# Mixer A's convolution blocks built before the mixers and passed through DRAM; its convolution from step 4, mixer C from step 11 in 16 places

### What is the reference?

```python
def trunk_layer(x, mod, s0, rows, lb, p):
    h = rmsnorm(x, p["norm_mix_g"]) * (1 + sc_m) + sh_m
    mix, s_final = token_mixers(h, s0, rows, lb, p)
    x = x + g_m * mix
    h = rmsnorm(x, p["norm_ffn_g"]) * (1 + sc_f) + sh_f
    x = x + g_f * swiglu(h, p["ffn_w13"], p["ffn_w2"])
    return x, s_final

def token_mixers(h, s0, rows, lb, p):
    z = h @ p["w_in"]
    ...
    # A: depthwise convolution of width 31, layer norm, silu
    u = a_val * jax.nn.sigmoid(a_gate)
    u = along_grid(lambda t: depthwise_conv(t, p["conv_a_w"]), u, rows, vertical=False) + p["conv_a_b"]
    y_a = jax.nn.silu(layernorm(u, p["ln_a_g"], p["ln_a_b"])) @ p["w_out_a"]
    # B: gated linear recurrence in both directions
    y_b, s_final = hgrn2_branch(q, f_fw, f_bw, i_in, g_out, s0, lb, p["hgrn_norm_g"], p["w_out_b"])
    # C: short gated convolution of width 3
    u = along_grid(lambda t: depthwise_conv(t, p["conv_c_w"]), c_c * c_x, rows, vertical=True)
    y_c = (c_b * u) @ p["w_out_c"]
    ...
```

### What does the change do?

All 32 weight blocks of a layer are built before that layer's convolution and stored to DRAM (`wg_d`, 6 MB a layer). In layer 0 VectorE builds them, in steps -2 to 2; those of layer 1 are built by GpSimd during layer 0's feed-forward network. Two buffers carry a block from its build to its store. The convolution loads a whole unit's blocks (768 KB) into one of three buffers by SyncE's queue. The units of mixer A stand at two of the three places of steps 4 to 7, not at every second place of steps 6 to 10; each later part of mixer A moves forward with them (normalisation from step 9, its way through DRAM issued at state store 19 and not 25, silu at step 11 and not 14). Mixer C has 16 places from step 11. Weight loads are moved accordingly, and the last norm's output buffers are 12, not 16.

```diff
-NY = 16
+NY = 12
-A_AT, C_AT = 3, 41
+A_AT, C_AT = 3, 33
-A_HALO = {5: 1, 9: 0}
-A_TAB, A_CONV, A_LN, A_TN, A_SILU = 12, 15, 32, 33, 39
-NWG = 5
-MODS = [(b, s) for b, s in zip(range(4, 12), (3, 5, 7, 9, 10, 12, 13, 15))]
+A_HALO = {4: 1, 8: 0}
+A_CONV = {9 + 3 * (v // 2) + v % 2: v for v in range(8)}
+A_SUMS = {n + 1 + v % 2: v for n, v in A_CONV.items()}
+A_STAT = {n + 2 + v % 2: v for n, v in A_CONV.items()}
+A_LN, A_TN, A_SILU = 22, 24, 31
+WG_BUF = (0, 1, 2, 1, 2, 1, 2, 1)
+WG_AT = {9: (3,), 11: (4, 5), 13: (6, 7)}
+MODS = list(zip(range(4, 12), ((3, 0), (4, 1), (5, 2), (7, 0), (10, 0), (11, 1), (12, 2), (14, 0))))
...
+def build_place(s, i):
+    n = 3 * (s + 2) + i
+    return range(3 * n, 3 * n + 3) if n < 6 else range(2 * n + 6, 2 * n + 8) if n < 13 else ()
...
 def pe_a_conv(K, l, v):
     pe.wait_ge(S[f"uld{1 if v < 4 else 0}"], (l, 15))
+    pe.wait_ge(S[f"wld{WG_BUF[v]}"], (l, v))
+    wt = K.wgb[WG_BUF[v]]
...
-        pe.wait_ge(S["wgp" if w % 2 == 0 else "wgd"], (l, w))
...
-                i = pe.e.matmul(out, lhsT=K.wg[w % NWG][:, (wh * 3 + d) * 128:(wh * 3 + d) * 128 + 128],
+                i = pe.e.matmul(out, lhsT=wt[:, q * 768 + (wh * 3 + d) * 128:q * 768 + (wh * 3 + d) * 128 + 128],
...
-C_IN = {0: (0, 0), 1: (0, 1), 2: (0, 2), 3: (0, 3), 5: (1, 0), 6: (1, 1), 7: (1, 2), 8: (1, 3)}
-C_OUT = {2: [(0, 0)], 3: [(0, 1)], 4: [(0, 2), (0, 3)], 7: [(1, 0)], 8: [(1, 1)], 9: [(1, 2), (1, 3)]}
+C_IN = {8 * ch + o: (ch, g) for ch in range(2) for g, o in enumerate((0, 1, 3, 5))}
+C_OUT = {8 * ch + o: [(ch, g)] for ch in range(2) for g, o in enumerate((2, 4, 6, 7))}
...
-def a_build(K, eng, sig, l, w):
+def a_build(K, eng, l, w):
...
-    eng.wait_ge(S["zav"], (l, 7))
-    if w >= NWG:
-        eng.wait_ge(S["cmm"], (l, w - NWG))
-    eng.e.tensor_tensor(out=K.wg[w % NWG][:]...
+    if w >= 2:
+        eng.wait_ge(S[f"wst{w % 2}"], (l, w - 2))
+    eng.e.tensor_tensor(out=K.wg[l][w % 2][:]...
...
 def dve_fill(K, l, s, i):
...
+    if l == 0:
+        if (s, i) == (-2, 0):
+            a_tables(K, K.dve, l)
+        for w in build_place(s, i):
+            a_build(K, K.dve, l, w)
...
 def pool_program(K):
...
+                if l + 1 < L and hf == 0 and jj >= 5:
+                    if jj == 5:
+                        h_ready(K, gp, (l, "f"), 3)
+                        a_tables(K, gp, l + 1)
+                    for w in range(3 * (jj - 5), 3 * (jj - 5) + 3):
+                        a_build(K, gp, l + 1, w)
+                if l + 1 < L and hf == 1 and jj < 7:
+                    for w in range(18 + 2 * jj, 18 + 2 * jj + 2):
+                        a_build(K, gp, l + 1, w)
...
+def sp_wg_out(K, l):
+    for w in range(32):
+        sp.wait_ge(S["wg"], (l, w))
+        v, q = divmod(w, 4)
+        sp.e.dma_start(out=K.wg_d[l, v, :, q * 768:q * 768 + 768], in_=K.wg[l][w % 2][:]).then_inc(*S[f"wst{w % 2}"].up((l, w)))
+
+def sp_wg_in(K, l, v):
+    for i in range(2):
+        sp.wait_ge(S[f"wst{i}"], (l, 30 + i))
+    if v == 0:
+        diag_free(K, sp, l)
+    elif v == 1:
+        sp.wait_ge(S["zav"], (l, 7))
+    elif v == 2:
+        sp.wait_ge(S["ust0"], l)
+        sp.wait_ge(S["ust1"], l)
+    else:
+        sp.wait_ge(S["cmm"], (l, 4 * (v - 2) + 3))
+    sp.e.dma_start(out=K.wgb[WG_BUF[v]][:], in_=K.wg_d[l, v]).then_inc(*S[f"wld{WG_BUF[v]}"].up((l, v)))
...
 def sp_program(K):
...
+            if l == 0 and q == 0:
+                sp_wg_out(K, l)
...
-                if U in (5, 7):
-                    sp_a_in(K, l, 1 if U == 5 else 0)
-                if U == 25:
+                if U == 1:
+                    sp_wg_in(K, l, 0)
+                elif U == 5:
+                    sp_a_in(K, l, 1)
+                elif U == 7:
+                    sp_wg_in(K, l, 1)
+                    sp_a_in(K, l, 0)
+                    sp_wg_in(K, l, 2)
+                elif U in WG_AT:
+                    for v in WG_AT[U]:
+                        sp_wg_in(K, l, v)
+                elif U == 19:
                     sp_a_out(K, l)
```

More of the change, by code:

```diff
@@ L211 @@
            "osq", "osum", "oln", "orec", "pg", "osilu", "of", "ob",
-           "zag", "asig", "zav", "au", "auhi", "aulo", "apad", "halo", "tabh", "tabl", "wgp", "wgd", "cmm", "aev",
+           "zag", "asig", "zav", "au", "auhi", "aulo", "apad", "halo", "tabh", "tabl", "wg", "cmm", "aev",
            "accb", "sq2", "acq", "asum", "amean", "avar0", "avar", "aln", "ars", "at0", "at1", "ua",
@@ L231, in a_slot @@
     return 3 * s + i - A_AT
-def a_unit(n, at):
-    v, r = divmod(n - at, 2)
-    return v if 0 <= v < 8 and r == 0 else None
+def build_place(s, i):
+    n = 3 * (s + 2) + i
+    return range(3 * n, 3 * n + 3) if n < 6 else range(2 * n + 6, 2 * n + 8) if n < 13 else ()
 def a_group(v, q):
@@ L246, in c_place @@
     n = 3 * s + i - C_AT
-    return n if 0 <= n < 10 else None
+    return n if 0 <= n < 16 else None
 def mod_place(l, s, i):
-    return [(l, b) for b, at in MODS if at == s] if i == 0 else []
+    return [(l, b) for b, at in MODS if at == (s, i)]
 def f_mods(l):
@@ L264, in ring_order @@
                 (("mod", l, 4), 1, "modmm", (l, 4)), (("mod", l, 5), 1, "modmm", (l, 5)), (("mod", l, 6), 1, "modmm", (l, 6)),
-                (("mod", l, 7), 1, "modmm", (l, 7)), (("mod", l, 8), 0, "modmm", (l, 8)), (("mod", l, 9), 3, "modmm", (l, 9)),
+                (("mod", l, 7), 1, "modmm", (l, 7)), (("mod", l, 8), 0, "modmm", (l, 8)), (("mod", l, 9), 0, "modmm", (l, 9)),
                 (("CCX", l), 1, "zcx", (l, 1, 3)), (("mod", l, 10), 0, "modmm", (l, 10)), (("CBD", l), 3, "zd", (l, 1, 3)),
@@ L374, in write_program @@
     K.ub_d = nc.dram_tensor("ub", [2, 128, 6144], BF16, kind="Internal").ap()
+    K.wg_d = nc.dram_tensor("wg", [L, 8, 128, 3072], BF16, kind="Internal").ap()
     K.tb_d = nc.dram_tensor("tb", [2, 128, 2048], F32, kind="Internal").ap()
@@ L379, in write_program @@
               "stst0", "stst1", "stst2", "stst3", "wc", "wd",
-              "ust0", "ust1", "uld0", "uld1", "tabd",
+              "ust0", "ust1", "uld0", "uld1", "tabd", "wst0", "wst1", "wld0", "wld1", "wld2",
               *(f"w{i}" for i in range(4)), *(f"y{i}" for i in range(NY))):
@@ L407, in write_program @@
     A.cur = outs - 8192
-    K.wg = [A.tile(f"wg{i}", [128, 768], BF16) for i in range(NWG)]
-    assert A.cur <= outs
+    K.wgb = [None, A.tile("wgb1", [128, 3072], BF16)]
+    A.cur = outs
+    K.wgb[0] = A.tile("wgb0", [128, 3072], BF16)
     A.cur = outs
@@ L428, in write_program @@
     K.ug = [A.tile(f"ug{i}", [128, GT]) for i in range(2)]
+    A.cur = diag + 12288
+    K.wg = [[A.tile(f"wg0{i}", [128, 768], BF16) for i in range(2)]]
+    A.cur = diag + 2048
+    K.tab = [A.tile("tab0", [128, 32, 2, 48], BF16)]
+    A.cur = outs
+    tabf1 = A.tile("tabf1", [128, 1536])
+    K.tab.append(A.tile("tab1", [128, 32, 2, 48], BF16))
+    K.wg.append([A.tile(f"wg1{i}", [128, 768], BF16) for i in range(2)])
+    assert A.cur <= ffa, (A.cur, ffa)
     A.cur = diag
@@ L449, in write_program @@
     K.keys = [A.tile(f"keys{i}", [128, 4, 640], BF16) for i in range(2)]
+    A.cur = r1 + 14336
+    K.tabf = [A.tile("tabf0", [128, 1536]), tabf1]
+    A.cur = r1 + 32768
     assert A.cur <= xb, (A.cur, xb)
@@ L471, in write_program @@
     A.cur = mix
-    K.tabf = A.tile("tabf", [128, 1536])
-    A.cur = mix
     K.acc = A.tile("acc", [128, 32, 128])
-    K.tab = A.tile("tab", [128, 32, 2, 48], BF16)
+    K.wgb.append(A.tile("wgb2", [128, 3072], BF16))
     K.accb = A.tile("accb", [128, 4, 2, 128], BF16)
@@ L646, in norm_free @@
     S = K.S
+    if tag[-1] == "m" and tag[0]:
+        for i in range(2):
+            eng.wait_ge(S[f"wst{i}"], (tag[0], 30 + i))
     if tag[-1] == "f":
@@ L1019, in pe_fill @@
         pe_a_proj(K, l, n)
[L1020 to L1025, removed]
+    if n in A_STAT:
+        pe_a_stat(K, l, A_STAT[n])
+    if n in A_CONV:
+        pe_a_conv(K, l, A_CONV[n])
     n = c_place(s, i)
@@ L1279, in act_fill @@
         act_a_sig(K, l, n)
[L1280 to L1285, removed]
+    if n in A_SUMS:
+        act_a_sums(K, l, A_SUMS[n])
     if n == A_LN + 1:
@@ L1318, in act_step @@
         act.wait_ge(S["scan"], (l, a))
+        if l == 0:
+            act.wait_ge(S["tabl"], l)
         if a >= 2:
@@ L1492, in a_build, with a_tables @@
     eng.wait_ge(S["tabh"], l)
-    eng.wait_ge(S["zav"], (l, 7))
-    if w >= NWG:
-        eng.wait_ge(S["cmm"], (l, w - NWG))
-    eng.e.tensor_tensor(out=K.wg[w % NWG][:].rearrange("p (a b c) -> p a b c", b=8, c=16), in0=apx(K.tab[:, 16 * ch + gi, 0, 0:1], [[16, 6], [0, 8], [1, 16]]),
-                        in1=apx(K.chan[:, 0:1], [[0, 6], [1, 8], [0, 16]]), op=ALU.mult).then_inc(*S[sig].up((l, w)))
+    if w >= 2:
+        eng.wait_ge(S[f"wst{w % 2}"], (l, w - 2))
+    eng.e.tensor_tensor(out=K.wg[l][w % 2][:].rearrange("p (a b c) -> p a b c", b=8, c=16), in0=apx(K.tab[l][:, 16 * ch + gi, 0, 0:1], [[16, 6], [0, 8], [1, 16]]),
```

(46 more changed lines are left out.)

### What does the profiler show before the change?

The page is one execution under the profiler, slowest core; times in us unless marked ns, Lnnn a source line. Parts: engine busy times, 40 slices in busy tenths (PEclk is TensorE's granted clock), DMA queues, the critical chain, the costliest instruction groups (busy, mean ns, idle before and its releaser), DMA issues.

```text
span 2581.5 us, 35743 instructions; the slowest of 8 cores (2565.0 to 2581.5 us)
## 1 busy us (share of the span) xinstructions
PE 2171.2 (84%) x12400; PEld 1017.9 (39%) x12400; DVE 1198.7 (46%) x1592; ACT 766.6 (30%) x1123; POOL 843.9 (33%) x849
## 2 busy tenths in 40 slices
PE   1575666788999899999987666688799989999998
PEld 0233432333444344444434343233344434444443
DVE  1447864676335422312264687557733452232226
ACT  1555543322222311011145554332222241101111
POOL 2446541276443300000143564116744330000012
PEclk9787878999999999999998887899999999999999
DMA  9216252213112243122261624232311312211213
GB/s 212 62 43 124 54 107 52 39 33 98 33 34 82 42 74 70 25 41 43 60 156 20 140 46 87 68 54 39 98 29 25 95 20 47 49 30 33 45 34 131
DMA packets 63840, 166.09 MB, mean 64 GB/s; under 512 B 31280, under 2 KB 40240, under 8 KB 53936
## 3 DMA queue, kind: packets, MB, share of 16 engines
q0 software_dynamic: 18544, 95.82, 21.2%
q1 hardware_dynamic: 45120, 67.98, 8.9%
HBM read 230.24 MB, written 29.36 MB: 101 GB/s over the span
## 4 chain that ended last, share of the span: by engine, by line
PE 67%; DVE 14%; issue 8%; DMA 4%; ACT 4%; POOL 3%; SPq 1%; DVEq 1%; ACTq 0%; POOLq 0%
PE ps L783 44%; PE ps L1166 12%; PE ps L1124 4%; PE ps L1106 3%; DMA wp<-wt 2%; DVE wk L1743 2%; PE ps L680 1%; PE ps L978 1%; DVE PT L1662 1%; DVE ntmp L762 1%; PE ps L862 1%; DMA tncm<-tb 1%; SPq L2124 1%; DVE wg L1496 1%; DVE em L1646 1%
## 5 line engine op out<-in xcount | busy, mean ns | idle before, releaser
L783 PE MATMUL ps<-h,wp 128*128 128x512 bf16 x6272 | 1477.9, 391 | 177.0 <-DVE qt L1674 42.6
L783 PEld LDWEIGHTS ps<-h,wp 128*128 128x128 bf16 x6272 | 618.1, 100 | 963.2 <-issue 292.8
L1894 DVE TENSOR_TENSOR act<-ps,sil 128x512 bf16<-128x512 f32 x176 | 121.4, 692 | 482.6 <-PE ps L783 473.3
L602 POOL DMA_DIRECT2D wp<-wt x120 | 66.2, 552 | 837.1 <-PE ps L783 621.2
L1166 PE MATMUL ps<-act,wp 128*128 128x512 bf16 x1408 | 305.5, 379 | 4.1 <-DVE act L1894 4.1
L1428 ACT ACTIVATE sil<-ps 128x512 f32<-128x512 f32 x176 | 104.6, 597 | 643.1 <-PE ps L783 643.1
L1416 ACT ACTIVATE sg<-ps 128x512 f32<-128x512 f32 x256 | 152.9, 597 | 439.0 <-PE ps L783 310.4
L1832 DVE SCALAR_TENSOR_TENSOR x<-ps,mod,x 128x512 f32<-128x512 f32 x192 | 144.2, 751 | 241.8 <-PE ps L1166 194.4
L1166 PEld LDWEIGHTS ps<-act,wp 128*128 128x128 bf16 x1408 | 137.5, 98 | 171.1 <-issue 5.9
L1812 POOL TENSOR_TENSOR mt<-mt,pr 128x512 f32<-128x512 f32 x96 | 138.0, 1438 | 161.9 <-DVE pr L1787 161.1
L1787 DVE TENSOR_TENSOR pr<-ps,sg 128x512 f32<-128x512 f32 x128 | 88.3, 690 | 142.4 <-ACT sg L1416 76.1
(11 more groups left out here) (146 smaller groups left out, 2162.8 us busy)
## 6 DMA issues: line engine op xcount, KB each, us to landing
wp<-wt POOLq DMA_DIRECT2D x52, 1024.0 KB, 9.2
wp<-wt POOLq DMA_DIRECT2D x48, 512.0 KB, 5.1
x<-xT SPq DMA_DIRECT2D x8, 2048.0 KB, 17.9
wp<-wt POOLq DMA_DIRECT2D x16, 704.0 KB, 6.5
xs<-x SPq DMA_DIRECT2D x4, 2048.0 KB, 6.9
x<-xs SPq DMA_DIRECT2D x4, 2048.0 KB, 12.6
yT<-yb SPq DMA_DIRECT2D x32, 256.0 KB, 2.7
ub<-stg SPq DMA_DIRECT2D x4, 1536.0 KB, 5.2
```

The costliest lines, as they stand in the source:

```text
L783: i = K.pe.e.matmul(K.ps[bank][:], lhsT=wt[:, off + kc * step:off + kc * step + 128], rhs=K.h[:, kc, GS[g]], start=(kc == 0), stop=(kc == ...
L1894: dve.e.tensor_tensor(out=K.ffa[:, jj, GS[g]], in0=K.ps[2 * (u % 2) + 1][:], in1=K.sil[u % 2][:], op=ALU.mult).then_inc(*S["fact"].up((l, ...
```

### How fast was the old version?

| | |
|---|---|
| time, median of 3 (us) | 2585.18 (2584.78 to 2754.26) |
| profiled execution, its own time (us) | 2582.51 |
| its span on the slowest core (us) | 2581.5 (cores 2565.0 to 2581.5) |
| granted TensorE clock, mean of the cores | 0.940 to 0.943 |
| busy: PE / DVE / ACT / POOL | 84% / 46% / 30% / 33% |
| the chain that ended last: PE / DVE / issue / DMA / ACT / POOL | 67% / 14% / 8% / 4% / 4% / 3% |
| HBM read / written (MB) | 230.24 / 29.36 |

### Faster or slower?

The kernel now needs 2.1% more time.

| | before | changed |
|---|---|---|
| time (us) | 2584.74 to 2585.18 | 2638.59, 2639.68 |
| ratio, 95% interval | | 1.0207 [1.0184, 1.0230] |
| span of the profiled run, slowest core (us) | 2581.5 | 2638.6 |
| granted TensorE clock, mean of the cores | 0.940 to 0.943 | 0.925 to 0.929 |
| busy PE / DVE / ACT / POOL | 84 / 46 / 30 / 33% | 82 / 45 / 29 / 32% |

The kernel became 54 us slower, 2.1%.

A forecast was written before the change was run, and what follows sets the result against it. In the mixers no engine is full and the chain of waits sets step length. Terms -24 - 20 - 12 + 12 + 10 = -34 us, about -42 with the clock, gave 2543 us, 2508 to 2585 in 8 of 10 cases.

The forecast's parts named there:

- 12 us charged for layer 0's builds: Layer 0's first steps: all 32 builds (30 us) move to VectorE, busy only 6 of 20 us there; 12 us added.
- strongest way to the other side: Store waits delay layer 0's norms 30 us, unit 2 waits 20 us per layer: about 2600 us; slower given 0.07.
- 5 us a layer for a convolution close behind its transfers: Convolution from step 4, behind mixer A's first way through DRAM: waits beyond what shorter steps hold, 5 us added per layer.
- up to 15 us: Convolution's unit 2, its blocks queued behind mixer A's first DRAM transfers: a wait of up to 15 us.
- the hidden way of mixer A: Mixer A's second way through DRAM, between normalisation and silu, runs under steps 10 and 11: 12 us less per layer.
- the builds taken out of the steps: Convolution steps: builds leave the chain, two units in each of four steps, not eight over five: 10 us less per layer.
- mixer C spread out: Mixer C's VectorE work spread over more steps: 6 us less per layer.
- Layer 1's builds under the feed-forward network cost nothing: Layer 1's builds, placed under the feed-forward network, were charged nothing.
- A clock nearer full in shorter pauses: Shorter pauses bring the clock nearer full, taking the forecast change from -34 to about -42 us.

### Why was the prediction wrong?

The prediction was 2543 us, 2508 to 2585, with faster, no change and slower at 0.37, 0.56 and 0.07; measured were 2639 us, 2.1% slower (ratio 1.0207 [1.0184, 1.0230]). The main cause is the building of layer 0's 32 weight blocks on VectorE in the first steps: with the table, the builds and their stores of layer 0 left out the changed kernel took 2591.05 us, 48 of the 54 us less.

- **The failed step: 12 us charged for layer 0's builds.** It was argued from VectorE being busy only 6 of 20 us there. That idle time is not free. The first steps are one chain through squares, statistics, norm and projection, and VectorE carries out its work in a fixed order, so a wait ahead of the norm delays every engine: at 80 to 100 us TensorE was busy 1.4 us, where it was 11 us before. The runs give 48 us (46 by the ratios of the runs to the kernel before). About 21 are waits on stores: the kernel took 2618.38 us when builds 2 to 23 did not wait for one. About 23 are the builds themselves: it took 2595.0 us when they were also cut to 16 of their 768 columns, which took 24 us off VectorE's busy time. The last 4, not clear of noise, are the table, its split (7.0 us on VectorE) and the stores. The split stood nowhere in the sum. The prediction named the store waits as its strongest way to the other side and priced them at 30 us of delay. They came, at about 20 us, with the builds' own time beside them, and the time went beyond the 2600 us given for that way; slower had been given a chance of 0.07, far too small.
- **The wait for a store had no price of its own.** A 192 KB store took 2.8 us at the median, but the first two took 16.4 and 15.2 us, while x and weights were still loading with the DMA engines full (share 1.02 at 60 to 80 us).
- **5 us a layer for a convolution close behind its transfers: 26 us a layer in the trace** (25.9 and 26.5 us between steps 3 and 5). The convolution's unit 2 waits 12.2 and 11.0 us for its weight blocks, and the "up to 15 us" held for it. What was missed is a load of modulation weights wanted one step earlier: TensorE waits 15.1 us for it in layer 0 and 16.3 in layer 1, and with it alongside the store of the convolution's input takes 13.0 us, not 5.1. With this load issued ahead of GpSimd's border work the kernel took 2617.95 us, 21 less (though the load then ran beside the gathers of the convolution's input for unit 0, a new wait of 7.8 us). With unit 2's blocks issued ahead of the gathers it took 2622.31 us, 17 less. By the ratios these are 18 and 13 us, each alone and in both layers together.
- **The gains were real but smaller.** Forecast were 56 us in all from the hidden way of mixer A, the builds taken out of the steps, and mixer C spread out. From step 5 on the traces show 24.6 us in layer 0 and 16.4 in layer 1, 41 in all; what was gained in steps 4 and 5 is hidden in the loss there. Part of mixer A's gain went to a new wait of 7.2 and 7.5 us: GpSimd's order puts mixer C's clearing, which waits for mixer A's store, ahead of a weight load that TensorE needs.
- **Layer 1's builds under the feed-forward network cost nothing: right, as far as the traces show.** Layer 0's feed-forward network, with these builds beside it on GpSimd, takes 385.6 us from its first to its last product on VectorE, and took 385.7 us before. No run took these builds away.
- **A clock nearer full in shorter pauses: wrong in sign.** The pauses grew, and the mean granted clock fell from 0.94 to 0.93.

With layer 0's building left out and three orders mended (the two told above, and the weight load ahead of mixer C's clearing) the kernel took 2564.66 us, ratio 0.9929 [0.9907, 0.9952]. Against the 2591.05 us without the building alone, the three changes of order gave back 26 us. The 0.7% are an upper bound of what the new places gave: the kernel before builds layer 0's blocks and this one does not. In layer 1, where both kernels build, the traces show a gain of 5 us, less than the cores of one execution differ by. Not settled is how much of the rest, another 10 to 25 us of what had been expected, is held by the gathers that are late for the convolution's first unit (9.9 us, with the moved weight load beside them) and by the longer store of mixer A (10.7 us, not 3.6).

### What carries over to other kernels?

An idle engine has room only if its idle time is not the waiting of the chain you add to: ask what stands behind the new instruction in that engine's fixed order, and add the whole latency of whatever it waits for, read at that moment of the run, when the DMA engines may be full. Two buffers between a 1 us producer and a store are too few when the DMA engines are full (a wait of 14.9 us), and even stores of 2 us cost waits of 0.2 to 1.9 us. When a consumer is moved forward, list every transfer that it and its neighbours need and where each stands in its queue; here moving three lines of order was worth 26 us with layer 0's building left out, about half as much as the whole loss.

### What did the runs show of the hardware?

- VectorE's conversion of the table (128x1536, f32 to bf16) took 4.58 us in the changed kernel, 5.67 us with builds 2 to 23 not waiting for stores, and 5.26 us with the builds also cut to 16 columns. It started 0.7 us behind, 0.4 us ahead and 0.05 us behind the start of GpSimd's clearing of the keys (4.4 us), and each time it ended 0.9 us behind the end of the clearing. The multiplication behind it (128x1536) took 2.40 us beside GpSimd's squares, and 1.76 us in the kernel before, where GpSimd stood idle. Builds beside GpSimd's squares took up to 1.79 us, and 0.96 us at the median. The Trainium skill (SBUF — State Buffer, "SBUF: two separate sides") names a port that GpSimd and VectorE share as one of the two places where accesses contend. These rows agree in kind; no run here took away GpSimd's work alone.
- TensorE's granted clock went to 0.50 (1.2 GHz) in the 20 us in which it was busy 1.4 us, and stood at 0.67 in the next 20 us, with 7.1 us busy.
- The 1.5 MB store of the same channel half in layer 0 took 5.1 us in the kernel before and 13.0 us in the changed one, beside the 1 MB weight load issued 0.4 us ahead of it. It took 14.3 us where the only change was that unit 2's blocks were issued ahead of the gathers, and 7.3 us where that weight load was issued 13.6 us ahead of it.
